# A two-part mixer kernel on one core: weight rounding on ScalarE, and projections and products put into other stretches

**Profiler page.** How to read it: one execution, slowest core, us unless ns; L and a number is a source line. 1 busy time by engine, 2 the same in 40 slices (tenths; PEclk the granted TensorE clock), 3 DMA queues, 4 the chain that set the end, 5 groups by cost and what they waited for, 6 DMA issues and landing times.

```text
span 3718.3 us, 44394 instructions
## 1 busy us (share of the span) xinstructions
PE 3428.0 (92%) x16512; PEld 2787.2 (75%) x16512; DVE 1769.0 (48%) x2634; ACT 907.8 (24%) x1780; POOL 1568.3 (42%) x2013
## 2 busy tenths in 40 slices
PE   7989989999999999899899899889969989999988
PEld 6778888886786677677677587778757767788767
DVE  4733688774124454533523546675552444412343
ACT  3222212223014432333012322222221122310021
POOL 3454582233452245534444254353314334424423
PEclk9999999999999999999999999999979999999999
DMA  3122121111131021231112111010102101211211
GB/s 116 46 71 60 45 87 26 46 49 47 56 96 41 26 66 34 63 102 40 50 48 91 66 46 29 29 35 22 30 17 88 51 24 46 63 46 37 80 37 68
DMA packets 297208, 196.98 MB, mean 53 GB/s; under 512 B 25365, under 2 KB 277273, under 8 KB 297017
## 3 DMA queue, kind: packets, MB, share of 16 engines
q1 hardware_dynamic: 271241, 132.77, 13.0%
q10 hardware_dynamic: 25776, 61.56, 4.5%
HBM read 168.87 MB, written 25.44 MB: 52 GB/s over the span
## 4 chain that ended last, share of the span: by engine, by line
PE 62%; DVE 11%; PEld 3%; ACT 3%; issue 2%; POOL 2%; DMA 1%; ACTq 0%; PEldq 0%; DVEq 0%; POOLq 0%
PE ps L344 49%; PE ps L982 2%; PEld ps L344 2%; PE ps L1622 2%; POOL w_lo L3070 1%; PEld ps L2562 1%; PE ps L2051 1%; PE ps L995 1%; ACT wrk L1010 1%; POOL w_hi L3065 1%; PE ps L2460 1%; PE ps L1915 1%; PE ps L2447 1%; PE ps L2438 1%; DVE wrk L2604 1%
## 5 line engine op out<-in xcount | busy, mean ns | idle before, releaser
L3065 POOL TENSOR_TENSOR w_hi<-w_raw,pool_one 128x256 fp32r<-128x256 f32 x1004 | 682.0, 708 | 2097.7 <-PE ps L344 2060.6
L344 PE MATMUL ps<-h_hi,w_hi 128*128 128x512 f32 x2928 | 1212.3, 414 | 94.9 <-POOL w_lo L3070 28.2
L344 PE MATMUL ps<-h_hi,w_lo 128*128 128x512 f32 x2928 | 1158.1, 396 | 0.0
L344 PE MATMUL ps<-h_lo,w_hi 128*128 128x512 f32 x2928 | 1157.3, 395 | 0.0
L3070 POOL TENSOR_TENSOR w_lo<-w_raw,w_hi 128x256 fp32r<-128x256 f32 x1004 | 887.3, 913 | 23.1
L344 PEld LDWEIGHTS ps<-h_hi,w_hi 128*128 128x128 f32 x2928 | 560.7, 192 | 265.9 <-issue 104.2
L344 PEld LDWEIGHTS ps<-h_hi,w_lo 128*128 128x128 f32 x2928 | 559.0, 191 | 123.1
L344 PEld LDWEIGHTS ps<-h_lo,w_hi 128*128 128x128 f32 x2928 | 561.9, 192 | 107.6 <-issue 5.5
L344 PE MATMUL ps<-y_hi,w_hi 128*128 128x512 f32 x704 | 287.7, 409 | 15.8 <-issue 11.9
L344 PE MATMUL ps<-y_hi,w_lo 128*128 128x512 f32 x704 | 276.0, 392 | 0.0
L344 PE MATMUL ps<-y_lo,w_hi 128*128 128x512 f32 x704 | 276.0, 392 | 0.0
(11 more groups left out here) (399 smaller groups left out, 3950.7 us busy)
## 6 DMA issues: line engine op xcount, KB each, us to landing
w_raw<-in_w_in SPq DMA_DIRECT2D x87, 512.0 KB
w_raw<-in_even_w_in SPq DMA_DIRECT2D x48, 512.0 KB
away<-wrk ACTq DMA_DIRECT2D x64, 256.0 KB, 2.1
w_raw<-in_odd_w_in SPq DMA_DIRECT2D x32, 512.0 KB
wrk<-away ACTq DMA_DIRECT2D x24, 512.0 KB
wrk<-in_x ACTq DMA_DIRECT2D x16, 512.0 KB, 8.0
w_raw<-in_w_br SPq DMA_DIRECT2D x32, 256.0 KB
w_raw<-in_even_w_out SPq DMA_DIRECT2D x24, 256.0 KB
```

Of the source, the lines that this page charges most:

```text
L344: mm = nc.tensor.matmul(ps[:, b, 0:n], w[:, slot, k, :], rhs(part, k, b), start=(k == 0 and q == 0), stop=(k == nk - 1 and q == 2))
L3065: ins = nc.gpsimd.tensor_tensor(hi, raw, one[:, 0:2], ALU.mult)
```

**Starting point.**

| | before |
|---|---|
| median of 3 runs | 3718.22 us |
| the profiled execution | 3720.16 us, its span 3718.3 us |
| PE busy | 3428.0 us (92%) |
| DVE busy | 1769.0 us (48%) |
| ACT busy | 907.8 us (24%) |
| POOL busy | 1568.3 us (42%) |
| mean granted clock of TensorE | 0.966 |
| share of the chain that ended last: PE line 344 (dense matmuls) | 49% |

**Computes.**

```python
h = rms_norm(x, g_pre)
proj = h @ w_in + b_in                    # split into the inputs of A..E, their gates z, five merge gates
mem_kv = rms_norm(mem, g_mem) @ w_mem_kv  # E's keys and values; w_mem_kv_2 for even and odd
y_n = branch_n(...) * silu(z_n)           # n = A, B, C, D, E, width 512
x = x + rms_norm(sum_n sigmoid(gate_n) * (y_n @ w_br[n]) @ w_out, g_post)
# even layer: dilated attention of 4 heads in 3 groups of distances (joined with softmax weights),
#             pool branch: (sum of the last 2, 4, 8, 16 x) / n - x, mixed with w_pool,
#             memory attention with even q;   x += concat(parts * silu(z)) @ even_w_out
# odd layer: spatial mix in chunks, memory attention
```

**Modification.** ScalarE rounds the weight tiles of the memory projections, with one instruction for a tile, and GpSimd writes only their remainders. D x is no longer mixed with E's keys: it is projected after C's k and v. B's taps begin earlier and 28 instead of 22 steps of the second half lie in this section. E's products with silu(z) are taken behind E's attention, while D is merged; the split into parts is shared by ScalarE and VectorE. The dilated attention's transposes and mixes stand later in the order. In the even layer even q is projected beside the last head too, stored in DRAM and read back later; pool x goes to the upper half of `acc`; the loads of x are no longer waited for by ScalarE, and the first output product runs beside the pool sums.

```diff
-B_FIRST, B_SECOND, B_END, B_TAPS = 364.0, 552.0, 706.0, 22
+B_FIRST, B_SECOND, B_END, B_TAPS = 308.0, 498.0, 706.0, 28
...
-    def project(name, r, dst, bias=None, rhs=None, n=HALF, before=None, ready=None, pace=1.0):
+    def project(name, r, dst, bias=None, rhs=None, n=HALF, before=None, ready=None, pace=1.0, after=None):
...
+                if after:
+                    after(act, j)
...
-            if sum_there:
-                sum_there(dve)
             for j in range(r.n):
                 for b in range(2):
                     yield when(r, j, b)
+                    if sum_there and b == 0:
+                        sum_there(dve, j)
...
+    def gate_products(name, o, z_first, us=8.0):
+        gated = sig.take("y_gated", 8)
+        def f_dve(dve):
+            for b in range(2):
+                ngates[b] += 1
+                for j in range(4):
+                    yield (4 * b + j) / 8
+                    if j == 0:
+                        dve.wait_ge(gate_loaded[b], 16 * ngates[b])
+                    nc.vector.tensor_tensor(o(j, b), o(j, b), gate_tiles(z_first[b])[:, j, :],
+                                            ALU.mult).then_inc(gated.sem, 1)
+        stage(name, us, dve=f_dve)
+        return gated
+    def gate_parts(name, o, gated, before, us=8.0):
+        rounded = sig.take("y_rounded", 8)
+        done = sig.take("y_done", 8)
+        part = lambda t, j, b: t[:, j, b * HALF:(b + 1) * HALF]
+        def f_act(act):
+            out_ready(act, before.t0 + before.n - 1, 1)
+            for i in range(8):
+                yield i / 9
+                act.wait_ge(gated.sem, gated.nth(i))
+                nc.scalar.activation(part(y_hi, i % 4, i // 4), o(i % 4, i // 4), ACT.Copy).then_inc(rounded.sem, 1)
+        def f_dve(dve):
+            out_ready(dve, before.t0 + before.n - 1, 1)
+            for i in range(8):
+                yield (i + 0.9) / 9
+                dve.wait_ge(rounded.sem, rounded.nth(i))
+                nc.vector.tensor_tensor(part(y_lo, i % 4, i // 4), o(i % 4, i // 4),
+                                        part(y_hi, i % 4, i // 4).bitcast(F32), ALU.subtract).then_inc(done.sem, 1)
+        stage(name, us, ("act", "dve"), act=f_act, dve=f_dve)
+        return done
...
-    project("A project", r_a, a_tile, lambda j: col("b_aqkv", j))
+    project("A project", r_a, a_tile, lambda j: col("b_aqkv", j), after=lambda act, j: round_tile(act, r_a.t0 + j + 2))
...
+    def round_tile(act, t):
+        if t in act_tiles:
+            act.wait_ge(raw_loaded[t % 2], 32 * (t // 2) + 32)
+            act.wait_ge(dense_out, 2 * t - 2)
+            nc.scalar.activation(w_hi[:, t % 2], w_raw[:, t % 2], ACT.Copy).then_inc(hi_by_act, 1)
...
+    def memory_kv(name, w_kv, which, kind, place, after_wide, rounded=False):
         r = run(2, *both(w_kv, kind * W))
         rhs = rhs_of_memory(which)
+        if rounded:
+            r.rounded = len(act_tiles)
+            act_tiles.extend(range(r.t0, r.t0 + r.n))
...
+                round_tile(act, r.t0 + j + 2)
...
-    def memory_beside(name, w_kv, which, kind, place, w_wide, first, at, bias, pace):
...
-    memory_beside("E k, D x", weights("w_mem_kv"), 0, 0, at_kv[0], w_in, C_DX, at_dx, lambda j: col("b_dx", j), 1.45)
-    memory_kv("E v", weights("w_mem_kv"), 0, 1, at_kv[0] + 1, True)
+    for kind in range(2):
+        memory_kv("E k v", weights("w_mem_kv"), 0, kind, at_kv[0] + kind, kind == 0, True)
     b_glu(0)
     for n, name in enumerate(("even", "odd")):
         for kind in range(2):
-            memory_kv(f"{name} k v", weights(f"{name}_w_mem_kv_2"), 1, kind, at_kv[1 + n] + kind, (n, kind) == (0, 0))
+            memory_kv(f"{name} k v", weights(f"{name}_w_mem_kv_2"), 1, kind, at_kv[1 + n] + kind, (n, kind) == (0, 0), True)
...
     at_ckv = project_away("C k v", run(1, *both(w_in, C_CKV)), lambda j: col("b_ckv", j))
+    at_dx = project_away("D x", run(2, *both(w_in, C_DX)), lambda j: col("b_dx", j))
...
-    merge("D merge", merge_run(3), lambda i: col("b_gate", 24 + i), False, 10, halves_in(d_done), pace=D_PACE)
+    r_dm = merge_run(3)
+    merge("D merge", r_dm, lambda i: col("b_gate", 24 + i), False, 10, halves_in(d_done), pace=D_PACE)
...
+    e_gated = gate_products("E gated", wt, (6, 8))
     section()
     on("dense")
-    def e_there(dve):
-        dve.wait_ge(e_attended.sem, e_attended.nth(0))
-    stage("E attention there", 0.1, dve=e_there)
-    e_done = gate_stored("E gate", wt, (6, 8))
+    e_done = gate_parts("E gate in parts", wt, e_gated, r_dm)
...
-        length = len(slots) + 3.2
+        length = len(slots) + 4.0
...
-                events.append((i + 1.4, i, lambda m=m, g=g: turn(m, g)))
-                events.append((i + 2.2, i, lambda m=m, g=g, n=n: mix(m, g, n)))
+                events.append((i + 2.0, i, lambda m=m, g=g: turn(m, g)))
+                events.append((i + 3.0, i, lambda m=m, g=g, n=n: mix(m, g, n)))
             yield from in_time(events)
+            if h == 3:
+                pe.drain().then_inc(last_mixed.sem, 1)
...
-                events.append((i + 1.8, i, lambda m=m, g=g: copy(m, g)))
+                events.append((i + 2.4, i, lambda m=m, g=g: copy(m, g)))
...
-                events.append((i + 2.5, i, lambda m=m, g=g, n=n: take(m, g, n)))
+                events.append((i + 3.4, i, lambda m=m, g=g, n=n: take(m, g, n)))
...
+            at_eq2 = project_away("even q", run(2, *both(w2, C2_Q)), None, None, 1.2, lambda b: wt(9, b))
             r_px = run(2, *both(w2, C2_X))
-            project("pool x", r_px, acc_at, before=lambda act, j, b: head_free(act, 4))
+            def x_room(act, j, b):
+                head_free(act, 4)
+                if j == 3:
+                    act.wait_ge(last_mixed.sem, last_mixed.nth(0))
+            project("pool x", r_px, lambda j, b: acc_at(4 + j, b), before=x_room, pace=1.2)
+            def x_lower(act):
+                act.dma_start(acc[:, 0:4, :], x_fm.rearrange("k p t -> p k t")[:, 0:4, :]).then_inc(x_lower_in, 16)
+                stored_away(act)
+            stage("lower half of x back", 0.5, act=x_lower)
...
-    project("even q", run(2, *both(w2, C2_Q)), lambda j, b: acc_at(4 + j, b), before=lambda act, j, b: head_free(act, 4))
+    def first_sum(j, b):
+        return acc_at(j, b) if j < 4 else wt(j, b)
+    def x_there(dve, j):
+        dve.wait_ge(x_lower_in if j < 4 else x_upper_in, 16)
+    add_out("even out A", run(4, *both(w2o[0], 0), 4, 4), lambda pe, k, b: pe.wait_ge(join_done.sem, join_done.nth(3)),
+            x_there, first_sum, first_sum)
+    pool_summed = sig.take("pool_summed", 1)
+    def pool_sums_there(act):
+        act.wait_ge(pool_summed.sem, pool_summed.nth(0))
+    stage("pool sums there", 0.1, act=pool_sums_there)
...
+        act.wait_ge(join_done.sem, join_done.nth(3))
+        act.dma_start(wrk[:, 4:8, :], x_fm.rearrange("k p t -> p k t")[:, 4:8, :]).then_inc(x_upper_in, 16)
...
-    def x_upper(act):
-        act.wait_ge(join_done.sem, join_done.nth(3))
-        load(act, wrk[:, 4:8, :], x_fm.rearrange("k p t -> p k t")[:, 4:8, :])
-    on("side")
-    stage("last head joined", 22.0)
-    stage("upper half of x back", 0.5, act=x_upper)
...
-            x, src, s = acc[:, i, :], acc[:, i, :], 1
+            x, src, s = acc[:, 4 + i, :], acc[:, 4 + i, :], 1
...
+        dve.drain().then_inc(pool_summed.sem, 1)
+    stage("pool weights, upper half of x back", 5.0, act=p_load)
     stage("pool sums", 26.0, dve=p_dve)
-    def x_restore(act):
-        load(act, acc[:, 0:4, :], x_fm.rearrange("k p t -> p k t")[:, 0:4, :])
-        yield 0.95
-        loads_done(act)
-        act.drain().then_inc(x_is_back.sem, 1)
-    stage("x back", 10.0, act=x_restore)
-    section()
-    on("dense")
-    def first_sum(j, b):
-        return acc_at(j, b) if j < 4 else wt(j, b)
-    add_out("even out A", run(4, *both(w2o[0], 0), 4, 4),
-            lambda pe, k, b: pe.wait_ge(join_done.sem, join_done.nth(3)),
-            lambda dve: dve.wait_ge(x_is_back.sem, x_is_back.nth(0)), first_sum, first_sum)
-    on("aux")
+    def q_back(act):
+        act.dma_start(acc[:, 4:8, :], away[at_eq2:at_eq2 + 4].rearrange("j p t -> p j t")).then_inc(even_q_in, 16)
+    stage("even q back", 0.5, act=q_back)
...
+    def even_q_there(pe):
+        pe.wait_ge(even_q_in, 16)
+    stage("even q there", 0.1, pe=even_q_there)
...
-        def split(t, s, raw_count, nk):
+        def split(t, s, raw_count, nk, by_pool, rounded):
             pool.wait_ge(raw_loaded[s], raw_count)
-            for k in range(0, nk, 2):
+            if rounded is not None:
+                pool.wait_ge(hi_by_act, rounded)
+            for k in range(0, nk, 2) if rounded is None else ():
                 raw, hi, lo = w_raw[:, s, k:k + 2], w_hi[:, s, k:k + 2], w_lo[:, s, k:k + 2]
                 ins = nc.gpsimd.tensor_tensor(hi, raw, one[:, 0:2], ALU.mult)
-            ins.then_inc(hi_ready, 1)
-            pool.wait_ge(hi_ready, t + 2)
...
```

(55 more changed lines are left out.)

**Forecast.** TensorE was taken to set the time almost everywhere, so only its idle time and slow clock could be won. Terms of 12 + 7 + 25 + 4 = 48 us gave 3670 us, with a range of 3640 to 3698 us.

**Effect.** Change in run time: -1.4%.

The changed kernel takes 3664.34 us (median of 4 runs, 3659.85 to 3668.37) where the kernel before takes 3717.68 us (median of 4): a ratio of 0.9857 with a 95% interval of 0.9841 to 0.9872, or 53 us less. The profiled span fell by 59.6 us, from 3718.3 to 3658.7 us; that execution (3660.47 us) is one of the quicker ones.

A forecast was written before the change was run, and what follows sets the result against it.

The forecast's parts named there:

- Memory tiles, counted as 12 us: Beside the delta rule: ScalarE takes the first half of GpSimd's 7.4 us a tile; 12 us over roughly 130 us of tiles.
- VectorE as the bound of the chunks: Same stretch beside the delta rule: VectorE, busy 44.2 of 50 us, lets chunks run hardly more than a tenth faster.
- D x changes nothing by itself: First section: D x moves to where TensorE has other dense work; no gain counted for the move.
- E's gate, counted as 7 us: At E's gate: TensorE's one wait of 9.9 us shrinks with products taken before and the split shared; 7 us.
- Even q beside the last head, counted as 25 us: Last head: even q's four tiles of 48 matmuls, 45 us, fill TensorE's gaps; largest term, 25 us.
- The later places of transposes and mixes, counted as 4 us: Attention, all heads: later transposes and mixes give 4 us out of some 14 us of idle time each.
- The way to a slower kernel: ScalarE's waits for raw tiles hold up the delta rule, nine tiles delay the last head: 3735 us; slower by over 0.2%: 0.05.

**Why the forecast held, and which of its terms did not.**

The main cause of the 53 us is that TensorE no longer waits, and no longer runs slowly after waiting, at two places. One is E's gate: with it put back alone the kernel took 3688.5 us instead of 3664.3 us, and the stretch of 86.8 us became 108.6 us again. The other is the weight tiles of the memory projections beside the delta rule: with GpSimd rounding them again the kernel took 3680.9 us, and the first stretch ended at 956.2 instead of 937.2 us. The two are about 40 of the 60 us of the profiled spans. The remainder is the first section's order (5 us), the attention's later places (4.5 us) and the even layer's order (6 us). By medians the five parts put back, in the order rounding, first section, gate, even layer, places, cost 16.6, 8.7, 24.2, 12.3 and 6.8 us, together 69 us and more than 53. Each median carries several us of chance: in work that no edit touched, 803 us long before, the executions differ by up to 10 us.

The forecast was 3670 us in a range of 3640 to 3698 us, and 3664.3 us was measured. Direction and sum held, but by terms that missed in opposite directions, which is luck: 12 us were counted where 19 came (24 with the first section's order), 7 where 22 came, 25 where 8 came, and 4 where 4.5 came.

- **Memory tiles, counted as 12 us.** The forecast was that ScalarE takes half of GpSimd's work on each weight tile of the memory projections. The mechanism was right: GpSimd's 7.4 us a tile held TensorE, which waited 31.4 us behind it with ScalarE's rounding out and 17.5 us with it in. The size was not. Rounding alone gave 19 us (937.2 against 956.2 us), 8 of them because TensorE's 868 us of busy time had been 876 us at a lower clock. The forecast's 130 us of such tiles is also about what the tiles of the later layers alone take, and the eight tiles of E's keys and values became 8 us shorter as well (40 against 48 us).
- **VectorE as the bound of the chunks.** It was said that the chunks can hardly run more than a tenth faster since VectorE is busy for 44.2 of 50 us. Thirteen intervals between tiles of the later layers became 6% shorter (101.0 to 94.5 us), and 9% against the changed kernel with GpSimd rounding (103.8 us), which agrees. What was missed is that VectorE and GpSimd stretch each other: GpSimd's four rounding instructions lasted 2.33 us where VectorE was busy for 14 of 76 us, and 2.8 to 4.1 us where it was busy for 44 of 50. VectorE's 922 instructions of the first stretch took 578.6 us with GpSimd rounding and 566.2 us with ScalarE rounding. The Trainium skill, in "SBUF — State Buffer", section "SBUF: two separate sides", calls the port pair that the two share an exclusive lock, held for a whole instruction; on VectorE's side it names instructions in a two-port mode or with two inputs in SBUF. These durations agree with one engine delaying the other; no run here took the port apart from other causes.
- **D x changes nothing by itself.** With D x and B's taps put back and rounding kept, the first stretch took 942.5 instead of 937.2 us, so the new order gave 5 us. Which of the two did it was not tried.
- **E's gate, counted as 7 us.** With the gate's products taken earlier and its split shared by two engines, this stretch became 21.6 us shorter, three times as much. The forecast had priced one wait of 9.9 us. It missed the second, 4.5 us, behind VectorE's rotary tables that start after the gate, and the clock: the same 361 matmuls took 90.3 us at a mean granted clock of 0.91 and 83.2 us at 1.00. The Trainium skill says in "TensorE: Matmul & The Clock Gate", section "The HAM clock gate", that the throttled state is the default and activity releases it; the trace agrees, with the clock at 0.91 around a wait of 10 us and at 1.00 without it.
- **Even q beside the last head, counted as 25 us.** This is the term that failed. The forecast was that even q's four tiles fill TensorE's gaps beside the last head. It left the join ahead of the first output product in place, but counted no loss inside that product. The first half held: from head 2's join to the first matmul of the first output product, even q included, the kernel before needs 166.4 us and the changed one 139.8 us, 27 us less; 15.9 of the 139.8 us are still a wait for the last head's join. But 19 us were handed back at once, since the first output product and pool z then took 114.6 instead of 95.6 us. The pool sums, which VectorE had done beside even q, now stand between the additions of that product. With the sums left out the same work took 97.6 us, so they account for 17 of the 19 us. The net is 7.6 us for the last head and what follows, and 6 us with the even layer's order alone put back.
- **The later places of transposes and mixes, counted as 4 us.** The forecast was that they give TensorE less to wait for in all heads. Put back alone they cost 6.8 us by the median and 4.5 us in heads 0 to 2 by the trace, where idle time is 38.7 instead of 33.5 us; the last head shows nothing. Right in kind and about in size.
- **The way to a slower kernel.** It was that ScalarE's waits hold up the delta rule, and that nine tiles delay the last head's attention. It waited 1.1 us in all for raw tiles. The last head did become 12.4 us longer, but with 140 matmuls more inside it, which are 33 us when nothing waits (an estimate from 148 matmuls in 34.7 us in the kernel before).

**What to carry to other kernels.**

Price a wait of TensorE with the clock after it, by the busy time of the same matmuls at either clock, and look for the second wait that the first one's release starts. When work moves into a gap, ask what the engines besides TensorE did beside that work: here VectorE's sums lost their cover and stood in the way of the next product's additions. Forecasts of several terms can hit by cancellation, so each term wants its own run before it is believed. Where whole runs differ by chance as much as a part is worth, compare the stretch that the part touches, cut at the same instructions: here such stretches repeated within 4 us, and three of the four within 2 us.

**What the runs showed of the hardware that was not expected.**

- GpSimd's four instructions on 128x256 take 2.33 us with VectorE mostly idle and 2.8 to 4.1 us with it busy for 44 of 50 us, while ScalarE rounds the whole 128x1024 tile in 1.06 us (1.05 to 1.18 us over 24 tiles) beside the same VectorE load.
- The clock was 24 of the 60 us won in the two profiled executions: TensorE's busy time for 16512 matmuls fell from 3428.0 to 3404.2 us without any matmul being changed, at a mean granted clock of 0.966 and 0.974.
- Where nothing was changed, the same 803 us of work took up to 813 us in other executions. Nearly all of the difference is the time of the same matmuls, 765.6 to 774.6 us, at a mean granted clock of 0.98 in the shortest and 0.97 in the longest; TensorE's idle time stayed at 37 to 40 us. What lowers the clock there was not tried.
